# Residual edges of a down tile added at its end from a ScalarE copy, and residual loads issued from ScalarE's queue

## The chip, the cores and the metric

The program runs on the 8 cores of one Trainium2 chip, the same program on each core, with no exchange between the cores. Each core owns 1024 of the 8192 positions and all 2048 channels. The metric is the device time of the slowest core, in microseconds (us), as the median of the runs shown. The kernel before took 3049.1 us (three runs: 3043.02, 3049.1 and 3290.07).

## The reference, cut to what matters

One layer of an encoder. The two feed-forward blocks, at its start and near its end, are what the change touches:

```python
h = h + 0.5 * swiglu(rmsnorm(h, g1), w_gate, w_up, w_down)   # f1: 2048 -> 5632 -> 2048
n = rmsnorm(h); z = n @ W_in ...; h = h + m @ W_out          # two token mixers
h = h + 0.5 * swiglu(rmsnorm(h, g2), w_gate, w_up, w_down)   # f2: same shapes
h = h + sigmoid(rmsnorm(h) @ W_pg) * (p @ W_pp)
out = rmsnorm(h)

def swiglu(x, w_gate, w_up, w_down):
    return (silu(x @ w_gate) * (x @ w_up)) @ w_down
```

The mixer has a causal convolution of width 31, so each core also computes f1 for the 32 positions ahead of its own (the halo).

## The kernel before

**Layout.** Channels lie on the 128 partitions, positions on the free axis. A core's 1024 positions are two halves A and B of 512. In f1 the main products leave out the first 16 positions of each half (they run over 496), and these edges, 2 x 16 positions, are computed together with the 32 halo positions by separate small products of 64 columns.

**Slices.** The 5632 hidden channels are cut into three slices (16, 16 and 12 chunks of 128). For each slice the up products run first (gate and up, `strassen`, PE line 598), then a down stage. The down stages of slices 0 and 1 are the ones changed: each has 8 tiles, numbered q in a slice and n = 8i + q over both. There are four such stages, two in f1 and two in f2, with 16 tiles for each block. The third slice's down stage is of another kind and unchanged.

**A down tile.** It makes 256 output channels for both halves: four blocks of 128 channels x 512 positions, named (A,0), (A,1), (B,0), (B,1). It is one step of a Strassen-like scheme: 7 products (numbered 2, 5, 1, 4, 3, 7, 6 in the order of issue) of 8 matmuls each on PE (line 653), in place of 8 products. In f1 the halo product `dh` of the next tile stands behind product 5 (line 528, 32 matmuls of 64 columns). ScalarE copies product 2 out of its bank (`down_copy`, line 1024) before product 4 is added to that bank. VectorE makes the combinations P and Q, forms the weight sums of the next tile (lines 1313 to 1327), and adds half of each result to the residual (`residual`, line 1486).

**The window.** The residual h doesn't fit beside the operands, so it lies in DRAM (`hsp`; at first the input `xT`) and passes through two windows of four blocks, used by tiles in turn. A window's block is loaded (`win_in`, 256 KB), updated by VectorE, stored (`win_out`), and when that store has landed the block of tile n + 2 is loaded in its place. All these DMAs are issued by SyncE (`windows`, lines 2028 to 2050), in one order: store (A,1) and (B,0), wait for each to land and load its successor, then the same for (A,0) and (B,1). The weights come through GpSimd's queue (line 2008), one tile of 1024 KB for each down tile, into a ring of slots ahead of their use.

**The edges in f1.** VectorE begins each f1 down tile with `halo_down` (lines 1464 and 1466): it waits until all four blocks of the window have arrived, and adds the edges and the halo from PSUM. Only then come P and the rest. A store waits for its block's last addition (`h_ok`) and for the edges (`hh_ok`).

Of the kernel before, what the change touches and what calls it, by code (L numbers as in the profile page):

```python
# [38 lines left out]
class Marks:  # L39
# [11 lines left out]
    def ev(self, sem, event, frees=()):  # L51

        n = self.count.get(sem, 0) + 1
        self.count[sem] = n
        self.value[sem, event] = n
        for buf in frees:
            self.freed[buf] = (sem, n)
        return 1

    def at(self, sem, event):  # L60
        return self.value.get((sem, event), 1)
# [153 lines left out]
def build_nc():  # L215
# [275 lines left out]
    def wview(t):  # L491
        return ring[:, place[t], 0:nk_of(t) * 256].rearrange("p (k n) -> p k n", n=256)


    def pe_prog(e):
        tile = [0]
# [434 lines left out]
    def act_prog(e):  # L931
# [81 lines left out]
        def down_copy(s, i, q):  # L1013
# [9 lines left out]
            e.wait_ge(mm_ok, at(mm_ok, (s, "D", 2, n)))  # L1023
            e.activation(tP[u][:, lo:], ps[:, 4 * u, lo:], AF.Copy).then_inc(s4_ok, ev(s4_ok, (s, "D", n)))

        def ffn(s, nxt):
            halo = s == "f1"
            for i in range(3):
                for n, (x, j) in enumerate(glu_units(s, i)):
                    if x == H:  # L1030
                        silu_h(s, j)
                        continue
                    for fl in range(2):
                        silu(s, x, 2 * j + fl)
                        if s == "f1" and x == A and f_in(2 * j + fl):
                            lo, hi = f_in(2 * j + fl)
                            for dc in range(lo, hi):
                                if dc % 4 == 0:
                                    e.wait_ge(x_ld[B][dc // 4], 16)
                                square(s, B, dc)  # L1040
                            if hi == NDC:
                                std(s, B)
                js = pairs(s, i)
                if halo and i == 0:
                    silu_h(s, js[0])
                for j in js:
                    strassen(s, j, j + 1 if halo and j < js[-1] else None)
                if i < 2:
                    for q in range(8):
                        down_copy(s, i, q)  # L1050
                        if halo and q == 7:
                            silu_h(s, pairs(s, i + 1)[0])
            for x, q in down_units(2, halo):
                if x == H:
                    if q == 7:
                        e.wait_ge(hh_ok, at(hh_ok, (s, 2, 7)))
                        square_h(nxt)
                else:
                    for dc in (2 * q, 2 * q + 1):
                        if halo:  # L1060
# [157 lines left out]
    def dve_prog(e):  # L1218
# [239 lines left out]
        def halo_down(s, i, q, hd, c0):  # L1458
# [3 lines left out]
            for xx in (A, B):  # L1462
# [4 lines left out]
                                   hh[:, 2 * q:2 * q + 2, :], ALU.mult, ALU.add).then_inc(  # L1467
                hh_ok, ev(hh_ok, (s, i, q), [("bank", use)]))

        def down_strassen(s, i, q):  # L1470

            lo = HE if s == "f1" else 0
# [15 lines left out]
            def arrived(x, l):  # L1488
                v = hw_in[4 * u + 2 * x + l]
                e.wait_ge(v, 16 * at(v, (s, n, x, l)))  # L1490

            if s == "f1":
                for x in (A, B):
                    for l in range(2):
                        arrived(x, l)
                halo_down(s, i, q, w, 0)
            e.wait_ge(mm_ok, at(mm_ok, (s, "D", 5, n)))
            e.wait_ge(s4_ok, at(s4_ok, (s, "D", n)))
            e.tensor_tensor(P[:, lo:], P[:, lo:], ps[:, b + 1, lo:], ALU.add).then_inc(  # L1499
# [28 lines left out]
            if q == 7:  # L1528
# [6 lines left out]
            e.wait_ge(st_ok, at(st_ok, (s, "D", n, "p")))  # L1535
            residual(B, 1, P[:, lo:]).then_inc(
                st_ok, ev(st_ok, (s, "D", n, "h22"), [("tmp", (s, "DP", n)), ("tmp", (s, "DQ", n))]))
            following(1)
            if q == 7:
                next_pair(2, 1)  # L1540
# [473 lines left out]
    def sp_prog(e):  # L2014
# [7 lines left out]
        e.dma_start(out=hmask[:, :], in_=hmask_d).then_inc(cst, 16)  # L2022
        e.dma_start(out=dww[:, :, :], in_=dww_d.rearrange("p (c k) -> p c k", k=CW)).then_inc(cst, 16)

        def win_in(s, n, x, l):
            q, v = n % 8, hw_in[4 * (n % 2) + 2 * x + l]
            of = xTv[:, 2 * q + l, x * TN:x * TN + TN] if s == "f1" and n < 8 else hspv[:, x, 2 * q + l, :]
            e.dma_start(out=win(s, n % 2)[:, x, l, :], in_=of).then_inc(v, 16 * ev(v, (s, n, x, l)))  # L2028

        def win_out(s, n, x, l):  # L2030
            i, q, v = n // 8, n % 8, hw_out[4 * (n % 2) + 2 * x + l]
            e.wait_ge(h_ok, at(h_ok, (s, i, x, 2 * q + l)))
# [4 lines left out]

        def windows(s):

            e.wait_ge(xn_ok, at(xn_ok, (s, B, NDC - 1)))  # L2040
            for n in range(2):
                for x, l in ((A, 1), (B, 0), (A, 0), (B, 1)):
                    win_in(s, n, x, l)
            for n in range(16):
                for two in (((A, 1), (B, 0)), ((A, 0), (B, 1))):
                    for x, l in two:
                        win_out(s, n, x, l)
                    for x, l in two:
                        v = hw_out[4 * (n % 2) + 2 * x + l]
                        e.wait_ge(v, 16 * at(v, (s, n)))  # L2050
                        if n + 2 < 16:
                            win_in(s, n + 2, x, l)

        def resident(s, to, js):

# [150 lines left out]
```

## Time and profile before

| | value |
|---|---|
| median of three runs | 3049.1 us |
| the profiled execution | 3040.63 us |
| its span (slowest core) | 3039.1 us |
| spans of the eight cores | 3029.9 to 3039.1 us |
| PE busy | 96% |
| VectorE busy | 63% |
| ScalarE busy | 16% |
| mean granted clock of PE | 0.986 to 0.990 |

The profile's page counts busy time by engine; PE is TensorE's matmuls, DVE is VectorE, ACT ScalarE, POOL GpSimd, SP SyncE. Its shares are means over stages that differ, so each down stage is read by itself: in the trace the four of them are the only places with PE line 653, at 268 to 391, 593 to 714, 2230 to 2347 and 2541 to 2659 us.

### The profile page before, as it was taken

What the parts mean: (1) busy time and instruction counts of PE and PEld (TensorE: products, weight loads), DVE (VectorE), ACT (ScalarE), POOL (GpSimd) and SP (SyncE); (2) the same over time, 40 slices, a digit from 0 to 9 for tenths busy, and PEclk for the clock granted to TensorE, in tenths of its full rate; (3) what the DMA queues carried; (4) which work ended last, traced back from release to release, by engine and by line L of the source; (5) the groups of instructions that cost most, each with busy time, mean ns of one, the idle gap of its engine ahead of it and who ended that gap; (6) DMA issues with size and microseconds to landing.
All of it is one profiled execution on the core that took longest, in us unless ns stands there. A gap on an engine that the chain in (4) does not pass through costs nothing.

```text
span 3039.1 us, 49467 instructions; the slowest of 8 cores (3029.9 to 3039.1 us)
## 1 busy us (share of the span) xinstructions
PE 2909.8 (96%) x17753; PEld 1375.9 (45%) x17753; DVE 1912.6 (63%) x2983; ACT 479.6 (16%) x813; POOL 359.8 (12%) x453
## 2 busy tenths in 40 slices
PE   5999899989999999999999999999997999899997
PEld 2554355444544444444444444444443444344445
DVE  2477566866646887841788842256775777566467
ACT  2111011101112121030012030121100110011233
POOL 0000000000023031110022110220000000000431
PEclk9999999999999999999999999999999999999999
DMA  8545754476477768889859999855467646764643
GB/s 195 106 86 118 189 138 84 95 191 159 84 202 162 130 123 142 148 149 153 146 112 162 148 163 200 187 125 119 93 138 189 128 84 135 183 140 98 149 79 112
DMA packets 97517, 421.39 MB, mean 139 GB/s; under 512 B 12416, under 2 KB 16768, under 8 KB 58240
## 3 DMA queue, kind: packets, MB, share of 16 engines
q0 software_dynamic: 40880, 291.26, 54.1%
q1 hardware_dynamic: 56400, 126.97, 13.0%
q8 instruction: 148, 2.42, 0.3%
q14 instruction: 89, 0.73, 0.1%
HBM read 650.72 MB, written 58.72 MB: 233 GB/s over the span
## 4 chain that ended last, share of the span: by engine, by line
PE 76%; DMA 14%; DVE 5%; issue 3%; SPq 1%; ACT 0%; DVEq 0%; POOL 0%; POOLq 0%; ACTq 0%
PE ps L528 33%; PE ps L598 29%; PE ps L788 7%; DMA hsp<-h 6%; DMA hsp<-low 5%; PE ps L719 4%; DMA low<-xT 1%; PE ps L757 1%; DMA ring<-f1g 1%; DVE h L1226 1%; DMA h<-hsp 1%; DVE low L1226 1%; SPq L2028 1%; SPq L2035 0%; PE ps L653 0%
## 5 line engine op out<-in xcount | busy, mean ns | idle before, releaser
L528 PE MATMUL ps<-low,ring 128*128 128x512 bf16 (+1 forms) x4032 | 764.8, 348 | 2.8 <-DVE low L1715 2.8
L528 PEld LDWEIGHTS ps<-low,ring 128*128 128x128 bf16 x4032 | 347.5, 98 | 396.4 <-issue 16.2
L598 PE MATMUL ps<-low,ring 128*128 128x512 bf16 x1920 | 419.1, 379 | 2.1 <-DVE ring L1322 1.3
L598 PE MATMUL ps<-h,ring 128*128 128x496 bf16 x1824 | 388.4, 372 | 0.1
L1690 DVE SCALAR_TENSOR_TENSOR h<-low,dww_sb,h 128x512 f32<-128x512 bf16 x480 | 362.9, 820 | 0.0
L598 PEld LDWEIGHTS ps<-low,ring 128*128 128x128 bf16 x1920 | 187.5, 98 | 230.0 <-issue 4.9
L598 PEld LDWEIGHTS ps<-h,ring 128*128 128x128 bf16 x1824 | 177.0, 98 | 199.4 <-issue 1.3
L528 PE MATMUL ps<-h,ring 128*128 128x496 bf16 (+2 forms) x1024 | 203.5, 354 | 16.0 <-DVE h L1226 9.7
L653 PE MATMUL ps<-low,ring 128*128 128x496 bf16 x640 | 148.1, 385 | 30.0 <-DVE tmp L1499 28.0
L653 PE MATMUL ps<-h,ring 128*128 128x512 bf16 x640 | 147.1, 390 | 27.8 <-DVE ring L1322 26.9
L528 PEld LDWEIGHTS ps<-h,ring 128*128 128x128 bf16 x1024 | 100.7, 99 | 111.3 <-issue 24.2
L1920 POOL TENSOR_TENSOR rs<-rs,sq 128x512 f32<-128x512 f32 x105 | 126.0, 1200 | 200.2 <-ACT sq L949 197.0
L1765 DVE TENSOR_TENSOR tmp<-tmp,ps 128x512 f32<-128x512 f32 x32 | 22.0, 687 | 160.4 <-PE ps L788 160.4
L2008 POOL DMA_DIRECT2D ring<-win x96 | 51.8, 541 | 543.4 <-PE ps L528 382.7
L1381 DVE TENSOR_TENSOR tmp<-tmp,ps 128x512 f32<-128x512 f32 (+1 forms) x78 | 52.8, 678 | 97.5 <-PE ps L598 97.5
L528 PE MATMUL ps<-ring,low 128*128 128x512 bf16 x512 | 113.6, 379 | 0.0
L653 PEld LDWEIGHTS ps<-h,ring 128*128 128x128 bf16 x640 | 63.0, 100 | 111.5 <-issue 43.1
L788 PE MATMUL ps<-h,ring 128*128 128x512 bf16 x512 | 113.1, 379 | 0.0
L788 PE MATMUL ps<-low,ring 128*128 128x512 bf16 x512 | 112.8, 379 | 0.0
L653 PEld LDWEIGHTS ps<-low,ring 128*128 128x128 bf16 x640 | 61.3, 100 | 107.6 <-issue 48.5
L1124 ACT ACTIVATE tmp<-ps 128x512 f32<-128x512 f32 x64 | 37.8, 598 | 325.9 <-PE ps L528 325.8
L719 PE MATMUL ps<-h,ring 128*128 128x512 bf16 x384 | 83.2, 379 | 0.0
(194 smaller groups left out, 3163.2 us busy)
## 6 DMA issues: line engine op xcount, KB each, us to landing
ring<-win POOLq DMA_DIRECT2D x96, 1024.0 KB, 10.4
ring<-f1g POOLq DMA_DIRECT2D x22, 1024.0 KB, 11.5
ring<-f1u POOLq DMA_DIRECT2D x22, 1024.0 KB, 9.7
ring<-f2g POOLq DMA_DIRECT2D x22, 1024.0 KB, 12.1
ring<-f2u POOLq DMA_DIRECT2D x22, 1024.0 KB, 9.7
ring<-f1d POOLq DMA_DIRECT2D x16, 1024.0 KB, 10.4
hsp<-h SPq DMA_DIRECT2D x64, 256.0 KB, 7.2
hsp<-low SPq DMA_DIRECT2D x64, 256.0 KB, 6.4
```

Of the source, the lines that this page charges most:

```text
L528: ins = e.matmul(out, lhs(k), rhs(k), start=(first and k == 0), stop=(k == nk - 1), skip_group_check=True)
L598: ins = e.matmul(ps[:, b, lo:], w[:, k, :], xo[:, k, lo:], start=(k == 0 and m in (4, 3, 1, 6)), stop=(k == 7), skip_group_check=True)
L653: ins = e.matmul(ps[:, b, lo:], w[:, k, :], go[:, k, lo:], start=(k == 0 and m in (2, 5, 1, 7)), stop=(k == 7), skip_group_check=True)
L719: ins = e.matmul(ps[:, b, lo:], wt[:, k, l * 128:(l + 1) * 128], gbuf[:, k, x, lo:], start=(k == 0), stop=(k == nk - 1), skip_group_check= ...
L757: ins = e.matmul(ps[j * CR:(j + 1) * CR, CONV_BANKS[i], :], dg[p][rows, d, k, :], z_view(p, c)[rows, 2 + k:2 + k + TN], start=(k == 0), st ...
L788: ins = e.matmul(ps[:, b, :], wt[:, k, l * 128:(l + 1) * 128], src[:, k, :], start=(k == 0), stop=(k == NDC - 1), skip_group_check=True)
L1124: e.activation(tmp[:, i, :], ps[:, banks.where[use], :], AF.Sigmoid).then_inc(gate_ok, ev(gate_ok, use, [("bank", use)]))
L1226: e.scalar_tensor_tensor(xr(s, x, dc), hs[s][:, x, dc, :], vecs[:, vi, dc:dc + 1], rs[:, x, :], ALU.mult, ALU.mult).then_inc(xn_ok, ev(xn_ ...
L1381: e.tensor_tensor(tP[g][:, lo:], tP[g][:, lo:], ps[:, 2 + g, lo:], ALU.add).then_inc(st_ok, ev(st_ok, (s, j, "r", g)))
L1690: ins = e.scalar_tensor_tensor(R1[:, c, :], z[:, 2 + k:2 + k + TN], dww[:, c, k:k + 1], R1[:, c, :], ALU.mult, ALU.add)
L1920: e.tensor_tensor(rs[:, x, :], rs[:, x, :], sq[:, sqs.where.get((s, x, dc), 0), :], ALU.add).then_inc(sum_ok, ev(sum_ok, (s, x, dc), [("sq ...
L2008: e.dma_start(out=ring[:, place[t], 0:nk_of(t) * 256], in_=wd[name][j]).then_inc(w_ld[place[t]], 16)
```

## The change

The edges and the halo of an f1 tile are no longer added at the start of the tile. ScalarE copies `dh` out of PSUM (`down_h_copy`), and VectorE adds from that copy late in the tile, after both first additions to (B,1) (`halo_edges`), so that its wait for the four blocks is gone and the stores of the tile wait for this later step. SyncE issues stores alone. The loads are issued by ScalarE (`load_next`), one tile later in its own program, each behind a wait for the store of the same block; the loads of the first two tiles follow the first Strassen step of the block.

```diff
+        def down_h_copy(s, i, q):
+            use = (s, "dh", i, q)
+            k, freed = tmphs.take(use)
+            if freed:
+                e.wait_ge(freed[0], freed[1])
+            e.wait_ge(mm_ok, at(mm_ok, use))
+            e.activation(tmph[:, k, :], ps[:, banks.where.get(use, 0), 0:2 * HW], AF.Copy).then_inc(
+                s4_ok, ev(s4_ok, use, [("bank", use)]))
+        def load_next(s, n):
+            for x, l in ((A, 1), (B, 0), (A, 0), (B, 1)):
+                v = hw_out[4 * (n % 2) + 2 * x + l]
+                e.wait_ge(v, 16 * at(v, (s, n)))
+                win_in(e, s, n + 2, x, l)
...
+                    if j == LEAD[s]:
+                        e.wait_ge(xn_ok, at(xn_ok, (s, B, NDC - 1)))
...
+                        for n in range(2):
+                            for x, l in ((A, 1), (B, 0), (A, 0), (B, 1)):
+                                win_in(e, s, n, x, l)
                 if i < 2:
+                    if halo:
+                        down_h_copy(s, i, 0)
                     for q in range(8):
                         down_copy(s, i, q)
+                        if halo and q < 7:
+                            down_h_copy(s, i, q + 1)
+                        if 1 <= 8 * i + q < 15:
+                            load_next(s, 8 * i + q - 1)
...
+        def halo_edges(s, i, q, w):
+            use = (s, "dh", i, q)
+            e.wait_ge(s4_ok, at(s4_ok, use))
...
-            if s == "f1":
-                for x in (A, B):
-                    for l in range(2):
-                        arrived(x, l)
-                halo_down(s, i, q, w, 0)
...
             residual(B, 1, P[:, lo:]).then_inc(
                 st_ok, ev(st_ok, (s, "D", n, "h22"), [("tmp", (s, "DP", n)), ("tmp", (s, "DQ", n))]))
+            if s == "f1":
+                halo_edges(s, i, q, w)
...
-            for n in range(16):
-                for two in (((A, 1), (B, 0)), ((A, 0), (B, 1))):
-                    for x, l in two:
-                        win_out(s, n, x, l)
-                    for x, l in two:
-                        v = hw_out[4 * (n % 2) + 2 * x + l]
-                        e.wait_ge(v, 16 * at(v, (s, n)))
-                        if n + 2 < 16:
-                            win_in(s, n + 2, x, l)
+            for n in range(16):
+                for x, l in ((A, 1), (B, 0), (A, 0), (B, 1)):
+                    win_out(s, n, x, l)
+            for n in (14, 15):
+                for v in hw_out[4 * (n % 2):4 * (n % 2) + 4]:
+                    e.wait_ge(v, 16 * at(v, (s, n)))
```

**SyncE, tiles 0 to 2 of f1, before.** `hsp` is the residual in DRAM, `h` and `low` hold the two windows; a wait on hw_out is for a store to land.

```order
L2035 DMA hsp<-h 128x512 [waits h_ok,hh_ok] x2
L2028 DMA h<-xT 128x512 [waits hw_out1]
L2028 DMA h<-xT 128x512 [waits hw_out2]
L2035 DMA hsp<-h 128x512 [waits h_ok,hh_ok] x2
L2028 DMA h<-xT 128x512 [waits hw_out0]
L2028 DMA h<-xT 128x512 [waits hw_out3]
L2035 DMA hsp<-low 128x512 [waits h_ok,hh_ok] x2
L2028 DMA low<-xT 128x512 [waits hw_out5]
L2028 DMA low<-xT 128x512 [waits hw_out6]
```

The same place in the change:

```order
L2077 DMA hsp<-h 128x512 [waits h_ok,hh_ok] x4
L2077 DMA hsp<-low 128x512 [waits h_ok,hh_ok] x4
L2077 DMA hsp<-h 128x512 [waits h_ok,hh_ok] x4
L2077 DMA hsp<-low 128x512 [waits h_ok,hh_ok] x4
L2077 DMA hsp<-h 128x512 [waits h_ok,hh_ok] x4
```

The loads, and with them the waits for stores to land, are gone from SyncE; each row of stores now covers a whole tile.

**ScalarE, f1, down tiles 1 to 3 of the change.** Line 1030 is the copy of product 2 (`down_copy`), line 1039 the copy of `dh`, line 499 the load.

```order
L1030 ACTIVATE tmp<-ps 128x496 [waits g_ok,mm_ok]
L1039 ACTIVATE tmph<-ps 128x128 [waits hh_ok,mm_ok]
L499 DMA h<-xT 128x512 [waits hw_out1]
L499 DMA h<-xT 128x512 [waits hw_out2]
L499 DMA h<-xT 128x512 [waits hw_out0]
L499 DMA h<-xT 128x512 [waits hw_out3]
L1030 ACTIVATE tmp<-ps 128x496 [waits st_ok,mm_ok]
L1039 ACTIVATE tmph<-ps 128x128 [waits hh_ok,mm_ok]
L499 DMA low<-xT 128x512 [waits hw_out5]
L499 DMA low<-xT 128x512 [waits hw_out6]
L499 DMA low<-xT 128x512 [waits hw_out4]
```

Before, this place of ScalarE's program held only the copies of product 2:

```order
L1009 ACTIVATE tmp<-tmp 128x496 [waits st_ok]
L1011 ACTIVATE tmp<-tmp 128x496 [waits st_ok]
L1024 ACTIVATE tmp<-ps 128x496 [waits g_ok,mm_ok] x2
L1024 ACTIVATE tmp<-ps 128x496 [waits st_ok,mm_ok] x6
L983 ACTIVATE tmph<-ps 128x128 [waits g_ok,mm_ok]
```

Between one tile's copies and the next stand four loads with a wait each, for the stores of the tile before.

**VectorE, one f1 down tile, before** (line 1464: edges, 1466: halo, 1486: residual, 1313 to 1327: weight sums of the next tile):

```order
L1464 SCALAR_TENSOR_TENSOR low<-ps,low 128x2x16 [waits hw_in4,hw_in5,hw_in6,hw_in7,mm_ok]
L1464 SCALAR_TENSOR_TENSOR low<-ps,low 128x2x16
L1466 SCALAR_TENSOR_TENSOR hh<-ps,hh 128x64
L1499 TENSOR_TENSOR tmp<-tmp,ps 128x496 [waits mm_ok,s4_ok]
L1317 TENSOR_TENSOR Cc<-ring 128x1024 [waits w_ld2,mm_ok]
...
L1486 SCALAR_TENSOR_TENSOR low<-ps,low 128x496 [waits mm_ok,st_ok]
L1486 SCALAR_TENSOR_TENSOR low<-tmp,low 128x496 [waits hw_in7,st_ok]
L1313 TENSOR_TENSOR ring<-ring 128x1024 [waits w_ld2,mm_ok]
L1486 SCALAR_TENSOR_TENSOR low<-ps,low 128x496 [waits mm_ok,st_ok]
```

And in the change (1515: edges, 1517: halo, 1536: residual; the other line numbers are 38 to 50 higher):

```order
L1365 TENSOR_TENSOR ring<-ring 128x8x128 [waits w_ld2,ws_ok,mm_ok]
L1536 SCALAR_TENSOR_TENSOR low<-ps,low 128x496 [waits mm_ok,st_ok]
L1536 SCALAR_TENSOR_TENSOR low<-tmp,low 128x496 [waits hw_in7,st_ok]
L1515 SCALAR_TENSOR_TENSOR low<-tmph,low 128x2x16 [waits s4_ok]
L1515 SCALAR_TENSOR_TENSOR low<-tmph,low 128x2x16
L1517 SCALAR_TENSOR_TENSOR hh<-tmph,hh 128x64
L1351 TENSOR_TENSOR ring<-ring 128x1024 [waits w_ld2,mm_ok]
L1536 SCALAR_TENSOR_TENSOR low<-ps,low 128x496 [waits mm_ok,st_ok]
L1544 TENSOR_TENSOR tmp<-tmp,ps 128x496 [waits mm_ok,s4_ok]
```

The three small additions went from the head of the tile, where they waited for the window's four loads, to a place with two big operations left behind them.

## Rows read from the trace of the kernel before

**Rows 1.** The page, section 1: engine, busy us and share, instructions

```profile
PE 2909.8 (96%) x17753; PEld 1375.9 (45%) x17753; DVE 1912.6 (63%) x2983; ACT 479.6 (16%) x813; POOL 359.8 (12%) x453
```

**Rows 2.** Stretches, first to last line-653 matmul: length, busy (count), clock, DMA share, GB/s

```profile
267.76:391.48 123.72, 109.24 (x738) 52.89 (x737) 77.63 (x151) 5.58 (x10) 4.22 (x8) 0.94 0.73 177
592.94:714.19 121.25, 105.75 (x738) 51.63 (x737) 77.37 (x151) 5.58 (x10) 4.23 (x8) 0.99 0.72 177
2229.71:2346.57 116.86, 100.15 (x450) 43.76 (x449) 76.59 (x125) 5.41 (x9) 4.24 (x8) 0.96 0.72 173
2540.88:2658.96 118.08, 102.61 (x450) 44.23 (x449) 76.69 (x125) 5.41 (x9) 4.24 (x8) 0.94 0.73 172
```

**Rows 3.** Timeline of PE, f1 slice 0: start us, us, instructions [idle before]

```profile
280.66 3.51 PE L653 MATMUL ps<-low,ring 128*128 128x496 bf16 x16
...
293.55 3.51 PE L653 MATMUL ps<-low,ring 128*128 128x496 bf16 x16
...
353.57 3.24 PE L653 MATMUL ps<-low,ring 128*128 128x496 bf16 x8 [2.80 <-DVE tmp L1499]
```

**Rows 4.** Timeline of PE, f2 slice 0

```profile
2242.43 8.79 PE L653 MATMUL ps<-h,ring 128*128 128x512 bf16 x40
...
2254.70 8.79 PE L653 MATMUL ps<-h,ring 128*128 128x512 bf16 x40
...
2301.57 10.69 PE L653 MATMUL ps<-h,ring 128*128 128x512 bf16 x40 [8.81 <-DVE ring L1322]
```

**Rows 5.** Waits of VectorE and PE, f1 slice 0 (264 to 400): us, times, longest

```profile
DVE h L1464 <- DMA h<-xT: 20.3, 3, 7.3
DVE low L1464 <- DMA low<-xT: 19.9, 3, 7.1
...
PE ps L653 <- DVE tmp L1499: 14.2, 6, 3.1
```

**Rows 6.** The same waits, f2 slice 0 (2222 to 2358)

```profile
DVE low L1486 <- DMA low<-hsp: 11.8, 2, 8.7
...
PE ps L653 <- DVE ring L1322: 13.3, 3, 8.8
```

**Rows 7.** Timeline of VectorE, f1 slice 0

```profile
289.21 0.66 DVE L1486 SCALAR_TENSOR_TENSOR low<-ps,low 128x496 f32<-128x496 f32 x1
...
295.69 0.66 DVE L1486 SCALAR_TENSOR_TENSOR low<-ps,low 128x496 f32<-128x496 f32 x1
...
335.47 0.29 DVE L1464 SCALAR_TENSOR_TENSOR h<-ps,h 128x32 f32<-128x32 f32 x2 [7.32 <-DMA h<-xT]
```

**Rows 8.** Timeline of SyncE's queue, f1 slice 0: start and length of a group of issues

```profile
293.82 0.87 SPq L2035 DMA_DIRECT2D hsp<-low  x2
303.22 0.81 SPq L2028 DMA_DIRECT2D low<-xT  x2
304.18 1.11 SPq L2035 DMA_DIRECT2D hsp<-low  x2
310.02 1.24 SPq L2028 DMA_DIRECT2D low<-xT  x2
```

**Rows 9.** Timeline of SyncE's queue, f2 slice 0

```profile
2325.35 0.85 SPq L2035 DMA_DIRECT2D hsp<-h  x2
2338.20 0.80 SPq L2028 DMA_DIRECT2D h<-hsp  x2
```

**Rows 10.** Timeline of ScalarE, f1 slice 0

```profile
295.48 0.58 ACT L1024 ACTIVATE tmp<-ps 128x496 f32<-128x496 f32 x1 [12.31 <-PE ps L653]
```

**Rows 11.** DMA of 262 to 400 in 40 slices of 3.45 us; issues, KB, us to landing

```profile
DMA  9930399198943999349990799719998299973999
GB/s 180 218 71 0 86 164 221 66 252 154 248 186 59 302 193 292 68 75 322 192 306 25 132 281 220 273 23 253 169 211 257 29 295 152 196 265 37 303 215 277
...
hsp<-h SPq DMA_DIRECT2D x16, 256.0 KB, 7.1
...
ring<-f1d POOLq DMA_DIRECT2D x3, 1024.0 KB, 10.2
```

More of the change, by code:

```diff
@@ L492, in wview, with win_in @@
         return ring[:, place[t], 0:nk_of(t) * 256].rearrange("p (k n) -> p k n", n=256)
+    def win_in(e, s, n, x, l):
+        q, v = n % 8, hw_in[4 * (n % 2) + 2 * x + l]
+        of = xTv[:, 2 * q + l, x * TN:x * TN + TN] if s == "f1" and n < 8 else hspv[:, x, 2 * q + l, :]
+        e.dma_start(out=win(s, n % 2)[:, x, l, :], in_=of).then_inc(v, 16 * ev(v, (s, n, x, l)))
     def pe_prog(e):
@@ L1047, in ffn @@
                     strassen(s, j, j + 1 if halo and j < js[-1] else None)
+                    if j == LEAD[s]:
+                        e.wait_ge(xn_ok, at(xn_ok, (s, B, NDC - 1)))
+                        if s == "f2":
+                            for x in (A, B):
+                                for q in range(4):
+                                    e.wait_ge(h_sp[x][q], 32)
+                        for n in range(2):
+                            for x, l in ((A, 1), (B, 0), (A, 0), (B, 1)):
+                                win_in(e, s, n, x, l)
                 if i < 2:
+                    if halo:
+                        down_h_copy(s, i, 0)
                     for q in range(8):
                         down_copy(s, i, q)
+                        if halo and q < 7:
+                            down_h_copy(s, i, q + 1)
+                        if 1 <= 8 * i + q < 15:
+                            load_next(s, 8 * i + q - 1)
                         if halo and q == 7:
@@ L1468, in halo_down @@
                 hh_ok, ev(hh_ok, (s, i, q), [("bank", use)]))
+        def halo_edges(s, i, q, w):
+            use = (s, "dh", i, q)
+            e.wait_ge(s4_ok, at(s4_ok, use))
+            down = tmph[:, tmphs.where.get(use, 0), :].rearrange("p (k n) -> p k n", n=HW)
+            for x in (A, B):
+                e0 = HN + x * HE
+                e.scalar_tensor_tensor(w[:, x, 0:2, 0:HE], down[:, :, e0:e0 + HE], 0.5, w[:, x, 0:2, 0:HE],
+                                       ALU.mult, ALU.add)
+            e.scalar_tensor_tensor(hh[:, 2 * q:2 * q + 2, :], down[:, :, 0:HN], 0.5, hh[:, 2 * q:2 * q + 2, :],
+                                   ALU.mult, ALU.add).then_inc(hh_ok, ev(hh_ok, (s, i, q), [("tmph", use)]))
         def down_strassen(s, i, q):
@@ L2023, in sp_prog @@
         e.dma_start(out=dww[:, :, :], in_=dww_d.rearrange("p (c k) -> p c k", k=CW)).then_inc(cst, 16)
[L2025 to L2028, printed above, removed]
         def win_out(s, n, x, l):
@@ L2038, in windows @@
         def windows(s):
-            e.wait_ge(xn_ok, at(xn_ok, (s, B, NDC - 1)))
-            for n in range(2):
+            for n in range(16):
                 for x, l in ((A, 1), (B, 0), (A, 0), (B, 1)):
-                    win_in(s, n, x, l)
-            for n in range(16):
-                for two in (((A, 1), (B, 0)), ((A, 0), (B, 1))):
-                    for x, l in two:
-                        win_out(s, n, x, l)
-                    for x, l in two:
-                        v = hw_out[4 * (n % 2) + 2 * x + l]
-                        e.wait_ge(v, 16 * at(v, (s, n)))
-                        if n + 2 < 16:
-                            win_in(s, n + 2, x, l)
+                    win_out(s, n, x, l)
+            for n in (14, 15):
+                for v in hw_out[4 * (n % 2):4 * (n % 2) + 4]:
+                    e.wait_ge(v, 16 * at(v, (s, n)))
         def resident(s, to, js):
```

## The prediction, made before the changed kernel ran

> **What bounds the kernel now.** I read the views in this order: the page's busy times, the waits of PE, the stretches of the down stages, then the timelines of PE, VectorE and SyncE's queue inside them. PE is busy 96% of the span [rows 1], so only what lets it idle or run slowly can be won back. Each of the four down stages is one such place. From its first to its last line-653 matmul a stage takes 123.72, 121.25, 116.86 and 118.08 us [rows 2], together 479.9 us.
>
> What they would take unstalled, the timelines say. In f1, tile 1 begins at 280.66 and tile 2 at 293.55, with no wait between: 12.89 us for a tile [rows 3]. Eight are 103.1; the last tile carries an up step's halo product, 64 matmuls of 64 columns in place of 32, and by their columns (2048 more, where half of a 3.51 us group of sixteen, 8 x 496 columns, takes 1.76) that is 0.9 us, so 104.1 us for the stage. In f2, tiles follow each other at 2242.43 and 2254.70 where nothing waits [rows 4]: 12.27 us, 98.2 for eight. Four stages are 2 x 104.1 + 2 x 98.2 = 404.6 us. **The excess is 479.9 - 404.6 = 75.3 us**, 19.6, 17.2, 18.7 and 19.9 by stage. It is all that a change to the feeding of these stages can give.
>
> Who is late there: in f1 slice 0 PE waits six times for VectorE's P (line 1499), 14.2 us. VectorE waits six times for a load, 20.3 us for the `h` window and 19.9 for the `low` one [rows 5], and it does so at line 1464, the edges at the head of the tile, 7.32 us at one of them [rows 7]. The granted clock of that stretch is 0.94 [rows 2], and after a wait of 2.80 us eight matmuls take 3.24 us where sixteen take 3.51 [rows 3]: that is the lower level, 1.2 GHz, after PE stood still, so a wait costs more than its length. In f2 PE waits 13.3 us for a weight sum (line 1322), 8.8 of it at once [rows 4, 6]; VectorE stands before it at line 1486 for a load, up to 8.7 us [rows 6]. So the chain is one: load late, VectorE late, PE idle, PE slow.
>
> Why the load is late: SyncE stores two blocks, waits for them, loads two, and only then stores the other two. In f1 a pair of stores goes out at 293.82, its loads at 303.22 (9.4 us), the second pair of stores at 304.18 and its loads at 310.02 [rows 8]: the last load of tile 3 is issued 16.2 us after the first store of tile 1. In f2 a pair needs up to 12.85 us (2325.35 to 2338.20) [rows 9]. These are latencies in series. The 16 DMA engines are busy 0.72 or 0.73 of the stages [rows 2].
>
> **Part 1, edges and halo moved (f1).** The three small operations stay: two of together 0.29 us [rows 7], and a third that I cost as much. They now read SBUF, not PSUM; I cost the difference at nothing, since VectorE is busy 77.6 of 123.7 us [rows 2]. What goes is the need for all four blocks at the tile's head. The first is now needed at its own residual, at 289.21 in a tile that began at 280.66, +8.6 us [rows 3, 7]. What is late next is the store: all of a tile's stores wait for the edges. In tile 1 the last residual begins at 295.69 [rows 7]; the edges come one weight sum earlier and the stores would go out at about 295.6, +15.0, where the first pair went out earlier before. The path from store to need is then 12.89 x 2 + 8.6 - 15.0 = 19.4 us for (A,1). Four stores and four loads must fit. By landing times of 7.1 us for a store [rows 11], and as much for a load, that is 14.2 us, inside it. Added on ScalarE: 16 copies of 128 elements, 0.58 us each at most (the price of a 496-element copy [rows 10]), 9 us over two stages in each of which ScalarE is busy 5.6 us of some 120 [rows 2]. It is hidden by the 12 us of each tile in which ScalarE waits for PE [rows 10]; without that cover it would cost those 9 us.
>
> **Part 2, loads from ScalarE's queue, stores alone on SyncE.** 128 loads move. In SyncE's queue two issues take 0.81 us [rows 8], 0.41 each; on ScalarE nothing before shows one, so I bound it by 0.41 and by a whole copy, 0.58: per tile 4 x 0.41 = 1.6 us, at most 2.3, in 12. I take 0.41, the same kind of instruction. The eight first loads (3.3 us) stand between ScalarE's last Silu of the first Strassen step and its next copy, which PE needs some 7 us later (four products of 1.76, half of the 3.51 of [rows 3]): nothing. On SyncE the stores of (A,0) and (B,1) lose their wait for a round trip: in f2 each store follows its own residual, and (A,1) has 2 x 12.27 = 24.5 us from its residual to its next use, against 14.2. This is what removes the f2 waits, where the edges play no part.
>
> What is queued behind a waiting ScalarE: the copy of product 2 of tile n + 2, behind the waits for the stores of tile n. In f1 these go out at +15.0 to +16.2. PE needs the copy before product 4 of tile n + 2, which follows products 2, 5 and 1 (5.3 us) and the halo product (some 1.2): the copy must begin by about 25.8 + 5.9 = +31 to +32. So the last store has **about 14 us to land** before PE waits. In f2, by the same count without a halo product, the last store goes out near +13 and the copy is due at about +29: 16 us.
>
> **The sum.** 75.3 us of excess, less what remains. Between both ends: nothing comes back (0, if the loads stay as late), or all (75.3). The nearest rows are f1's tile 1 and f2's tile 1, which ran without waiting because their loads were early: they lie at the upper end. I leave 1 us a stage for its first and last tile, 4 in all: **-71 us**. The profiled execution took 3040.63 us, so the next would take about 2969. The median shown is 3049.1, 8.5 higher, its fastest run 3043.02; I add 5 us: **2974 us**.
>
> **Rivals.**
> - **The DMA engines become the bound.** A tile moves 1.05 MB of weights and 8 blocks of 0.26 MB, 3.15 MB. At 177 GB/s with 0.73 busy a full set of engines carries 242 GB/s; 3.15 MB take 13.0 us, more than f1's 12.89 and f2's 12.27. At that rate 16 x 0.1 + 16 x 0.7 = 13 us of the 71 are lost again: 2987. If a third stream of packets costs a tenth of the rate, a tile takes 14.3 us, 55 us are lost, and it is about 3029. Against it: slices of 3.45 us reach 302 to 322 GB/s [rows 11], a weight tile can be late by several tiles, and the 16 engines dip to 0.2 and 0.3 between the 9s [rows 11]. For it: a tile's 10.2 us for its weights [rows 11] overlap the new stores.
> - **Latency stays; only issue time is saved.** If moving loads to another queue does not let them overlap the stores, the loads land as late as now and VectorE waits at line 1486 in both blocks. Then only issue time comes off: 4 x 0.41 us a tile, and 24 tiles wait (six of eight in four stages), 39 us if all of it stood ahead of what is waited for; half of it does, since SyncE issues the four loads in two pairs, so 20 us: 3026 with the 5 us for the median, and 3045 if none of it is on the path. The Trainium skill, DMA: Bandwidth & Descriptors, Issuing engines are not separate DMA queues, says that DMAs issued by different engines run on the same 16 engines and interleave, so that issuing from several saves only the sequencer's issue time. By that rule alone the gain is this rival's. The rows speak against it as the whole story here: what is in series before is not the transfers but SyncE's waits between them [rows 8].
> - **Slower: ScalarE is held by the stores.** If the four stores of an f1 tile land one after another at 7.1 us each [rows 11], the last lands 28.4 us after issue, 14 beyond the slack above. The copy for tile n + 2 is 14 us late against tile n, 7 us a tile; six of eight tiles in four stages make 168 us against the 75 of excess that go: 3040.6 + 168 - 75 + 5 = 3138, and more if the clock falls in the waits. It costs something from 14 us of landing on. It is slower than before where a tile loses over 75.3 / 24 = 3.1 us, from about 20 us of landing on. Against it: two stores that went out together landed together within 9.4 and 5.8 us [rows 8], 15.2 in series, and the weights overlapped only one pair; four at once should need less.
>
> **Chances.** Forecast 0.70; the DMA bound 0.15, two thirds of it below 3010; only issue time 0.07; held ScalarE 0.05; something unseen 0.03. A change of 2%, 61 us here, is about what a measurement of this kernel can tell from none, so faster means under 2988. The forecast's own bounds are 2961 (all the excess, nothing added for the median, and 4 us less for the scatter of runs) and 2988 (4 us more left in each stage, or the DMA bound at its mildest), nearly all of it faster; of the rivals only a little is. Faster 0.68, within 2% 0.27, slower 0.05. The range reaches from the forecast's lower end over two thirds of the DMA bound: 2961 to 3010, which leaves out 0.05 + 0.07 + 0.05 + 0.03 = 0.20.
>
> **What the changed profile would show.** If right: the four stages at 104 to 106 us (f1) and 98 to 101 (f2); no wait of VectorE for a load in them, PE's waits there under 2 us a stage against 14.2; clock 0.99 or 1.00 in them; DMA share up to 0.85 to 0.95, since the same bytes go in less time. ScalarE would wait for stores (line 499) without anyone waiting for its copy. If the DMA bound holds: share 0.97 or more and VectorE waiting for loads in the later tiles of f2 first. If only issue time: VectorE's waits at the residual line as long as before. If ScalarE is held: PE or VectorE waiting for line 1030. Wrong would be any stage over 110 us, or a gain outside these four stages of more than 5 us, which no step above provides.

## The result and the profile after

The changed kernel takes 2975.76 us (median of four runs: 2971.11, 3081.3, 2974.97, 2976.54). Its ratio to the kernel before is **0.9768, 95% interval 0.9746 to 0.979**, so it is 2.3% faster. Of the four runs of before beside it (3290.07, 3043.02, 3049.1 and 3554.23, median 3169.59) the two long ones are disturbed, as is the 3081.3 of the change, in which four cores had a clock of 0.95 to 0.96, and every ratio here leaves such runs out. The profiled execution took 2971.11 us against 3040.63, that is -69.5.

| | before | after |
|---|---|---|
| profiled execution | 3040.63 | 2971.11 |
| its span (slowest core) | 3039.1 | 2969.6 |
| spans of the eight cores | 3029.9 to 3039.1 | 2960.8 to 2969.6 |
| PE busy share | 96% | 98% |
| mean granted clock of PE | 0.986 to 0.990 | 0.991 to 0.995 |
| the four stages, slowest core | 479.9 | 411.9 |
| the four stages, mean of eight cores | 478.2 | 412.7 |

The page's section 1 after, beside [rows 1]:

```profile
PE 2895.3 (98%) x17753; PEld 1376.4 (46%) x17753; DVE 1914.3 (64%) x2983; ACT 482.6 (16%) x829; POOL 360.3 (12%) x453
```

Sixteen more ScalarE operations (829 against 813), and PE 14.5 us less busy with the same matmuls, which is clock. The four down stages (PE line 659 now), read as in [rows 2]: stretch and length, busy us (count) of PE, PEld, DVE, ACT and POOL, clock, DMA share, GB/s:

```profile
270.13:374.32 104.19, 103.40 (x738) 51.81 (x737) 78.28 (x149) 7.30 (x17) 4.23 (x8) 1.00 0.86 209
575.57:680.96 105.39, 103.39 (x738) 51.81 (x737) 78.64 (x149) 7.57 (x18) 4.23 (x8) 1.00 0.87 217
2193.68:2294.15 100.47, 98.09 (x450) 43.37 (x449) 77.49 (x127) 5.41 (x9) 4.23 (x8) 1.00 0.90 216
2487.37:2589.26 101.89, 98.09 (x450) 43.31 (x449) 77.61 (x127) 5.41 (x9) 4.23 (x8) 1.00 0.93 225
```

The stages lost 19.5, 15.9, 16.4 and 16.2 us, **68.0 of the 69.5** of the span. The clock in them is 1.00, and the DMA share has risen from 0.72 or 0.73 to 0.86 to 0.93. PE's busy time is at the stage's own length but for 0.8 to 3.8 us. Outside the stages little moved: on the core shown the first stage starts 2.4 us later (270.13 against 267.76), and the gaps between stages are 0.2, 2.8 and 1.1 us shorter. The later start is no cost of the change: over the eight cores the mean start is 264.3 us after and 264.8 before, and the cores of one execution differ by 9 to 10 us.

All waits of PE from the first stage to the last, in us, times and longest (line 1360 is the weight sum, line 1544 makes P):

```profile
PE ps L659 <- DVE ring L1360: 7.0, 7, 1.8
...
PE ps L659 <- DVE tmp L1544: 0.7, 2, 0.4
```

PE waits 7.7 us for VectorE in all four stages; before, it was 14.2 us for P in the first stage alone [rows 5] and 13.3 for a weight sum in the third [rows 6]. VectorE's waits for loads are gone in the first stage and add up to 1.0 us in the second. In the third and the fourth they are:

```profile
DVE h L1536 <- DMA h<-hsp: 1.6, 2, 0.8
...
DVE h L1536 <- DMA h<-hsp: 1.8, 3, 0.7
DVE low L1536 <- DMA low<-hsp: 1.1, 1, 1.1
```

SyncE's queue and ScalarE in f1 slice 0, timelines as in [rows 8, 10] (start, length, instructions, idle time before):

```profile
297.96 3.51 SPq L2077 DMA_DIRECT2D hsp<-low  x4
310.85 1.96 SPq L2077 DMA_DIRECT2D hsp<-h  x4
```

```profile
297.85 0.58 ACT L1030 ACTIVATE tmp<-ps 128x496 f32<-128x496 f32 x1 [10.01 <-PE ps L659]
300.46 0.28 ACT L1039 ACTIVATE tmph<-ps 128x128 f32<-128x128 f32 x1 [2.02 <-PE ps L534]
305.07 2.19 ACTq L499 DMA_DIRECT2D low<-xT  x4
```

A tile's four stores go out together every 12.89 us, PE's own pace. The loads begin 7.1 us behind the first of them (305.07 - 297.96). ScalarE is done with a tile's loads before PE's next product 2 is: what its copy waited for last, after 10.01 us without work, is PE and no store. Landing times in this stage (KB of each, median us from issue to landing):

```profile
hsp<-h SPq DMA_DIRECT2D x16, 256.0 KB, 7.8
...
h<-xT ACTq DMA_DIRECT2D x12, 256.0 KB, 9.8
hsp<-low SPq DMA_DIRECT2D x12, 256.0 KB, 7.9
low<-xT ACTq DMA_DIRECT2D x12, 256.0 KB, 11.1
```

### The profile page after: what moved, and what is told of

Its sections match the earlier page's. It is cut to its first block, busy times and chain, and to the rows that moved or that the text cites. A ratio compares the mean times of both kernels' runs of the same rounds, so it can differ in the third digit from the quotient of the medians.

```text
span 2969.6 us, 49459 instructions; the slowest of 8 cores (2960.8 to 2969.6 us)
## 1 busy us (share of the span) xinstructions
PE 2895.3 (98%) x17753; PEld 1376.4 (46%) x17753; DVE 1914.3 (64%) x2983; ACT 482.6 (16%) x829; POOL 360.3 (12%) x453
## 4 chain that ended last, share of the span: by engine, by line
PE 88%; DMA 5%; DVE 4%; issue 2%; ACT 0%; POOL 0%; SPq 0%; DVEq 0%; POOLq 0%; ACTq 0%
PE ps L534 34%; PE ps L604 31%; PE ps L659 9%; PE ps L794 7%; PE ps L725 4%; DMA h<-hsp 1%; DMA low<-xT 1%; PE ps L763 1%; DMA hsp<-h 1%; DMA ring<-f1g 1%; DVE h L1264 1%; DVE low L1264 1%; DMA low<-hsp 0%; DMA hsp<-low 0%; DMA ring<-f1u 0%
## 5 line engine op out<-in xcount | busy, mean ns | idle before, releaser
L659 PE MATMUL ps<-h,ring 128*128 128x512 bf16 x640 | 141.0, 379 | 6.2 <-DVE ring L1360 5.2
L659 PE MATMUL ps<-low,ring 128*128 128x496 bf16 x640 | 139.1, 372 | 2.8 <-DVE ring L1360 1.8
L794 PE MATMUL ps<-h,ring 128*128 128x512 bf16 x512 | 113.1, 379 | 0.0
L725 PE MATMUL ps<-h,ring 128*128 128x512 bf16 x384 | 83.2, 379 | 0.0
## 6 DMA issues: line engine op xcount, KB each, us to landing
ring<-f2g POOLq DMA_DIRECT2D x22, 1024.0 KB, 12.4
ring<-f1d POOLq DMA_DIRECT2D x16, 1024.0 KB, 10.9
```

The source lines that it names most:

```text
L659: ins = e.matmul(ps[:, b, lo:], w[:, k, :], go[:, k, lo:], start=(k == 0 and m in (2, 5, 1, 7)), stop=(k == 7), skip_group_check=True)
L725: ins = e.matmul(ps[:, b, lo:], wt[:, k, l * 128:(l + 1) * 128], gbuf[:, k, x, lo:], start=(k == 0), stop=(k == nk - 1), skip_group_check= ...
L794: ins = e.matmul(ps[:, b, :], wt[:, k, l * 128:(l + 1) * 128], src[:, k, :], start=(k == 0), stop=(k == NDC - 1), skip_group_check=True)
```

## The experiments

The change does three things at once: it moves the edges to the tile's end, it moves the loads to ScalarE's queue, and it puts **four stores ahead of the first wait for a landing** where there were two. The runs take these apart. Stage lengths are means over the eight cores of the profiled execution, in us; f1 and f2 stand for two stages each. Each ratio is to runs of before taken beside that kernel, not to the 3049.1 of the first row.

| kernel | stores before a wait | loads on | edges at | f1 | f2 | four stages | median us | ratio, 95% |
|---|---|---|---|---|---|---|---|---|
| before | 2 | SyncE | head | 243.8 | 234.3 | 478.2 | 3049.1 | 1 |
| e1_edges_only | 2 | SyncE | end | 241.5 | 236.8 | 478.2 | 3059.37 | 1.0022 [1.0009, 1.0034] |
| e6_stores_in_pairs | 2 | ScalarE | end | 243.4 | 238.5 | 481.8 | 3048.16 | 0.9997 [0.9985, 1.0009] |
| e7_four_stores_head | 4 | SyncE | head | 223.5 | 206.4 | 429.9 | 3002.12 | 0.9847 [0.9815, 0.9879] |
| e2_queue_only | 4 | ScalarE | head | 228.3 | 202.5 | 430.7 | 2993.38 | 0.9831 [0.9801, 0.986] |
| e3_one_queue_four | 4 | SyncE | end | 208.6 | 203.9 | 412.4 | 2970.81 | 0.9759 [0.973, 0.9787] |
| the change | 4 | ScalarE | end | 209.2 | 203.5 | 412.7 | 2975.76 | 0.9768 [0.9746, 0.979] |

**e1_edges_only.** The edges as in the change; SyncE's program as before.

```diff
-                        if 1 <= 8 * i + q < 15:
-                            load_next(s, 8 * i + q - 1)
...
+                for two in (((A, 1), (B, 0)), ((A, 0), (B, 1))):
+                    for x, l in two:
+                        win_out(s, n, x, l)
+                    for x, l in two:
+                        v = hw_out[4 * (n % 2) + 2 * x + l]
+                        e.wait_ge(v, 16 * at(v, (s, n)))
+                        if n + 2 < 16:
+                            win_in(e, s, n + 2, x, l)
```

> Part 1 alone: edges added late from the ScalarE copy, loads back on SyncE in the old order (two stores, two waits and loads, two stores, two waits and loads). Theory (waits in series make the loads late, and the edges at the tile's head set the date by which all four must be there in f1): f2 stages stay at 117 and 118 us; in f1 the first need moves from +3 to +8.6 us of the tile, the last to about +13, while stores start at +15 and the serial chain ends near +37 of a 25.8 + 11 us budget, so f1 stages fall to 106 to 112 us; total about 3015. Rival (late stores eat what the late need gives, so the edges alone bring nothing): f1 stages at 118 us or more, total 3040.

Measured: nothing comes back; the four stages take 478.2 us as before. The timeline of SyncE's queue in f1 slice 0 (slowest core), first stores of tile 2 and of tile 6:

```profile
315.28 0.84 SPq L2066 DMA_DIRECT2D hsp<-h  x2
321.56 5.82 SPq L499 DMA_DIRECT2D h<-xT  x2
327.55 0.81 SPq L2066 DMA_DIRECT2D hsp<-h  x2
331.99 0.86 SPq L499 DMA_DIRECT2D h<-xT  x2
...
386.64 0.97 SPq L2066 DMA_DIRECT2D hsp<-h  x2
```

Four tiles of SyncE's program take 386.64 - 315.28 = 71.4 us, 17.8 each, where PE wants a tile every 12.89 [rows 3]. What SyncE's queue waits for between those two:

```profile
SPq L2081 <- DMA hsp<-low: 27.3, 7, 10.4
SPq L2081 <- DMA hsp<-h: 27.2, 7, 10.1
```

54.5 of the 71.4 us are landings, and none is a wait for VectorE: the stores are ready when SyncE gets to them. Before, the same count is (377.71 - 311.41)/4 = 16.6 us a tile, in this timeline, with what the queue waited for between the two:

```profile
311.41 0.84 SPq L2035 DMA_DIRECT2D hsp<-h  x2
...
377.71 0.98 SPq L2035 DMA_DIRECT2D hsp<-h  x2
```

```profile
SPq L2050 <- DMA hsp<-low: 25.2, 6, 8.4
SPq L2050 <- DMA hsp<-h: 24.7, 7, 7.3
```

There too only landings hold it, 49.9 of 66.3 us. So SyncE's program was the slowest loop of the stage: two landings in series for each tile, 7.1 us each [rows 11] or 14.2 together, against PE's 12.89. Needing a load later in the tile shortens no loop. f1 is 2.3 us shorter than before and f2, where the edges play no part, 2.5 longer, so the 2.3 is no more than two executions differ by. The 106 to 112 us expected of an f1 stage were wrong (120.6 and 120.9), and the rival had it: the edges' place alone brings nothing that can be told.

**e2_queue_only.** The change with the edges back at the tile's head.

```diff
+            if s == "f1":
+                for x in (A, B):
+                    for l in range(2):
+                        arrived(x, l)
+                halo_down(s, i, q, w, 0)
...
-            if s == "f1":
-                halo_edges(s, i, q, w)
```

> Part 2 alone: loads from ScalarE's queue, stores alone on SyncE, edges again at the head of the tile from PSUM. Theory: f2 stages as in the full change (100 to 102 us); in f1 the four loads are due near +28.5 us but land near +32 to +34, 2 to 3 us a tile over six tiles, so f1 stages at 112 to 120 us; total about 2990 to 3005. Rival (the edges' place is of no weight, the queue does it all): f1 stages at 104 to 106 and the total at 2971 to 2977.

Measured: f2, where the edges play no part, has all its gain (202.5 against 203.5). f1 has 15.5 of its 34.6 us. In f1 VectorE waits at the head again (waits of f1 slice 0, slowest core):

```profile
DVE low L1498 <- DMA low<-xT: 13.8, 2, 7.0
...
PE ps L659 <- DVE tmp L1545: 5.5, 3, 2.9
```

Once the order of stores is mended, the place of the edges is worth the other 19.1 us.

**e3_one_queue_four.** e1 with one line changed: all four stores, then the four waits and loads, all on SyncE. ScalarE issues no load.

```diff
-                for two in (((A, 1), (B, 0)), ((A, 0), (B, 1))):
+                for two in (((A, 1), (B, 0), (A, 0), (B, 1)),):
```

> Everything on SyncE's queue, but all four stores of a tile go out before the first wait for a landing; then the four waits and loads. Edges late as in the change. Theory (it is the order of the waits, not a second queue): stages within 2 us of the full change in f1 and within 4 us in f2, where the next tile's first store can stand behind the last wait; total 2971 to 2985. Rival (a second queue is what lets loads overlap stores): f2 stages near 117 and the total above 3005.

Measured: 2970.81 us, as fast as the whole change. The stages of slice 0 in f1 and in f2 (slowest core), and SyncE's queue in f1:

```profile
269.31:373.60 104.29, 103.39 (x738) 51.82 (x737) 78.37 (x149) 7.57 (x18) 4.22 (x8) 1.00 0.83 206
2192.92:2294.51 101.59, 98.41 (x450) 43.23 (x449) 76.64 (x125) 5.41 (x9) 4.24 (x8) 1.00 0.88 209
```

```profile
297.15 3.42 SPq L2066 DMA_DIRECT2D hsp<-low  x4
303.78 2.59 SPq L499 DMA_DIRECT2D low<-xT  x4
310.05 2.71 SPq L2066 DMA_DIRECT2D hsp<-h  x4
```

The stores of two tiles stand 12.90 us apart (297.15, 310.05): one landing for each tile, and SyncE now waits for VectorE (waits of its queue from 297 to 362):

```profile
SPq L2065 <- DVE hh L1506: 12.1, 6, 5.6
```

The second queue carries none of the gain. The rule quoted in the prediction (the Trainium skill, DMA: Bandwidth & Descriptors, Issuing engines are not separate DMA queues: another issuing engine saves only issue time) agrees with this pair of runs, 412.4 and 412.7 us in the stages, whose difference is below what they can tell. The change as a whole gains more than issue time because it also reorders the waits.

**e6_stores_in_pairs.** The other way round: loads on ScalarE, edges at the end, but SyncE waits after each pair of stores.

```diff
-                for x, l in ((A, 1), (B, 0), (A, 0), (B, 1)):
-                    win_out(s, n, x, l)
...
+                for two in (((A, 1), (B, 0)), ((A, 0), (B, 1))):
+                    for x, l in two:
+                        win_out(s, n, x, l)
+                    for x, l in two:
+                        v = hw_out[4 * (n % 2) + 2 * x + l]
+                        e.wait_ge(v, 16 * at(v, (s, n)))
...
```

> The full change, but SyncE again waits for the first two stores of a tile to land before it issues the other two; the loads stay on ScalarE. Theory (a wait between the two pairs of stores is what makes blocks late, on whatever queue the loads are): f1 stages back at 115 to 130 us, since ScalarE is also held by the later landing, f2 stages at 108 to 118; total 3020 to 3060. Rival (what counts is that the loads are on a queue of their own): stages at 104 to 107 and 100 to 104, total 2971 to 2980.

Measured: 0.9997, back at the time of before, with two of the change's three edits in place. The f1 stages take 123.1 and 120.3 us, as expected; the f2 stages, at 119.8 and 118.7, are a little over the expected 118. But the waits are others (f1 slice 0, slowest core):

```profile
ACT tmp L1030 <- DMA hsp<-low: 52.4, 3, 17.6
DVE tmp L1544 <- ACT tmp L1030: 23.2, 5, 7.1
ACT tmp L1030 <- DMA hsp<-h: 23.1, 2, 12.4
...
PE ps L659 <- ACT tmp L1030: 10.8, 3, 3.8
```

No wait of VectorE for a load is left. The late stores now hold ScalarE, whose copy PE and VectorE need; PE runs this stage at a mean clock of 0.94, as before. This is the rival of the held ScalarE, at the price of the whole gain.

**e7_four_stores_head.** e3 with the edges at the head, to see whether e2's reading depends on the queue. The edit is e2's, made in e3.

> One queue, four stores ahead of the first wait, and the edges at the head of the tile from PSUM as before: the kernel before with the order of SyncE's program as the only change. Theory (order of the waits first, the edges' place second): f1 stages as with the queue change alone, 111 to 118 us, f2 stages at 101 to 104; total 2985 to 3000. Rival (the edges' place counts only because loads moved to ScalarE): f1 stages at 104 to 106, total under 2980.

Measured: 429.9 us in the stages, e2's 430.7. The median of 3002.12 is 2 us over the expected range, since on the slowest core the first f2 stage took 110.9 us; the eight cores' mean there is 104.7. In f1 slice 0 (slowest core):

```profile
DVE h L1487 <- DMA h<-xT: 18.3, 3, 6.4
...
PE ps L659 <- DVE tmp L1534: 6.8, 3, 2.6
```

Seven of the eight combinations of the three edits are now measured (what is missing is pairs of stores, loads on ScalarE, edges at the head): the order is worth 48.3 us with the edges at the head (478.2 to 429.9) and 65.8 with them at the end (478.2 to 412.4). The edges are worth 0.0 with the old order and 17.5 with the new (429.9 to 412.4). The queue is worth -0.8 (429.9 to 430.7) and -0.3 (412.4 to 412.7). By block the first of these is 4.8 us lost in f1 and 3.9 won in f2, from one execution of each kernel, and no further run says whether that is more than scatter.

**e4_loads_before_copy.** To price a held ScalarE: the change with `load_next` one step earlier in ScalarE's program, ahead of the tile's copy, so that the copy of tile n stands behind the stores of tile n - 1.

```diff
                     for q in range(8):
+                        if 1 <= 8 * i + q < 15:
+                            load_next(s, 8 * i + q - 1)
                         down_copy(s, i, q)
...
-                        if 1 <= 8 * i + q < 15:
-                            load_next(s, 8 * i + q - 1)
```

> The full change with the loads of a tile put ahead of ScalarE's copy of product 2 in place of behind it: ScalarE then waits for the last stores to land before a copy that PE needs at about +5 us of the tile. It measures the price of a held ScalarE. If the four stores land some 8 to 9 us after issue: each of about seven tiles a stage is 4 to 6 us late, stages of 130 to 145 us, total 3070 to 3130, PE waiting for the sum behind the copy. If stores landed within 4 us: no change from the full change.

Measured: ratio 1.0368 [1.0322, 1.0413], and 595.8 us in the stages. The first one, its waits, and one tile of it on PE:

```profile
267.89:420.17 152.28, 118.30 (x738) 55.35 (x737) 79.31 (x150) 6.80 (x18) 4.22 (x8) 0.87 0.61 150
```

```profile
ACT tmp L1030 <- DMA hsp<-h: 74.7, 4, 19.6
...
PE ps L659 <- ACT tmp L1030: 33.7, 7, 6.6
```

```profile
310.81 6.45 PE L659 MATMUL ps<-low,ring 128*128 128x496 bf16 x16 [4.60 <-ACT tmp L1030]
```

The stage is 48.1 us longer than the change's. PE's waits are 33.7 of it; the rest, 118.30 - 103.40 = 14.9, is the same matmuls at a mean clock of 0.87: a group of sixteen takes 6.45 us behind a wait of 4.60, where it takes 3.51 unstalled [rows 3]. The 130 to 145 us expected of a stage counted the waits and not the clock: the four take 145.0 to 153.4 (mean of cores), and the run 3155 us in place of 3070 to 3130. So the safety of the change hangs on one position in ScalarE's program.

**e5_half_loads.** What are the 7 us that the change leaves? From tile 2 on, each load leaves out the second half of its columns, so the output is not the reference's.

```diff
-        e.dma_start(out=win(s, n % 2)[:, x, l, :], in_=of).then_inc(v, 16 * ev(v, (s, n, x, l)))
+        to, c = win(s, n % 2)[:, x, l, :], TN if n < 2 else TN // 2
+        e.dma_start(out=to[:, 0:c], in_=of[:, 0:c]).then_inc(v, 16 * ev(v, (s, n, x, l)))
```

> The full change with each load from tile 2 on cut to its first 256 of 512 columns (the other columns of the residual are not fetched, so the output is not the reference's); stores and weights whole. It asks what the last 7 us of excess in the four stages are. Theory (loads land just late, since the 16 DMA engines are 0.86 to 0.93 busy there): stages at 104.1, 104.1, 98.4 and 98.4 us within 0.5, no wait of VectorE for a load. Rival (VectorE's own chain, or the first and last tiles): f2 stages stay at 100.5 and 101.9.

Measured (one run, 2963.03 us): stages of 104.0, 104.0, 98.6 and 98.6 us on all cores, 405.3 together, beside the 404.6 that the prediction worked out as unstalled. The DMA load of the steady tiles shows why. First the change, then e5, 61 us of f2 slice 0 each, on core 1 of both; the last two numbers are the DMA share and GB/s:

```profile
2219.00:2280.00 61.00, 59.03 (x273) 26.13 (x271) 43.92 (x73) 2.99 (x5) 2.64 (x5) 1.00 0.99 240
```

```profile
2209.00:2270.00 61.00, 60.87 (x280) 26.85 (x279) 45.53 (x76) 2.98 (x5) 2.64 (x5) 1.00 0.89 219
```

The change runs with its 16 DMA engines **0.99 busy** in the middle of an f2 stage, and loads there land 11.5 to 12.4 us after their issue (median). With a quarter of the residual's bytes gone the share is 0.89 (0.86 to 0.95 on the eight cores), and PE's waits are gone too, but for 0.4 us in an f2 stage (core 0). What the change leaves in f2 is the DMA engines' load.

**e8_f1_sync_f2_scalar.** e3's order in f1 and the change's in f2, in search of a version better than both.

```diff
+            if s == "f1":
+                for n in range(16):
+                    for two in (((A, 1), (B, 0), (A, 0), (B, 1)),):
...
+                return
```

> A version to beat both: f1 with loads on SyncE, four stores ahead of the waits (its stages were 104.3 and 104.0 us), f2 with loads on ScalarE (100.5 and 101.9). Theory: both stages keep those lengths, total within 3 us of the full change, not to be told from it. Rival: ScalarE free in f1 brings more, total under 2965.

Measured: 0.9761 [0.9742, 0.978], with 414.5 us in the stages. It can't be told from the change, which differs from it in f1's queue, or from e3, which differs in f2's.

**e9_quarter_weights.** The kernel before, its program and order untouched, but each feed-forward weight transfer after a slot's first brings only the first 1024 of up to 4096 columns, so the output is not the reference's.

```diff
-            e.dma_start(out=ring[:, place[t], 0:nk_of(t) * 256], in_=wd[name][j]).then_inc(w_ld[place[t]], 16)
+            c = 1024 if turn[t] > 1 and name[:2] in ("f1", "f2") else nk_of(t) * 256
+            e.dma_start(out=ring[:, place[t], 0:c], in_=wd[name][j][:, 0:c]).then_inc(w_ld[place[t]], 16)
```

> The kernel before, with every weight tile of f1 and f2 after a slot's first cut to its first 1024 of 4096 columns (the rest of the slot keeps old weights, so the output is not the reference's). SyncE's order of pairs and waits is unchanged. It asks why a store of 256 KB took 7 to 13 us to land. Theory (the weights' packets share the 16 DMA engines with the stores, so each step of the serial chain is long): landings fall to 2 to 4 us, the chain of four such steps fits in a tile, and the stages fall to 104 to 107 and 98.6 to 101 us. Rival (a fixed latency of each step): landings stay at 6 to 7 us and the stages at 115 or more.

Measured (one run, 2959.61 us): the slowest core's stages take 104.0, 104.4, 98.6 and 98.6 us. The first of them, its landings, and a wait of SyncE's queue from 285 to 360:

```profile
265.69:369.70 104.01, 103.41 (x738) 51.75 (x737) 78.48 (x152) 5.57 (x10) 4.22 (x8) 1.00 0.60 165
```

```profile
hsp<-h SPq DMA_DIRECT2D x16, 256.0 KB, 3.2
...
h<-xT SPq DMA_DIRECT2D x12, 256.0 KB, 3.1
```

```profile
SPq L2033 <- DVE h L1486: 10.9, 6, 2.2
```

The order of before, with edges at the head, costs nothing when a landing takes 3.2 us in place of 7.1 [rows 11]: two in series are 6.4 us, inside 12.89, and SyncE now waits for VectorE, as it did at no point of the 66.3 us read from before. The serial loop became the bound because the weights share the DMA engines and stretch each landing. The store and the load are the same 256 KB in both.

## Why the prediction was right or wrong

**The bound and its size: right.** All of the gain lies in the four stages, 68.0 of 69.5 us, and e5 and e9 reach 405.3 and 405.6 us in them, where the unstalled time was put at 404.6.

**Part 1, edges and halo moved: the step that failed.** It counted a path for one tile, from its store to the need two tiles later, and took what shortens the path for a gain. The bound was not that path but SyncE's loop, at 16.6 us a tile before. The prediction had read "latencies in series" off the same rows, and one tile's stores and loads alone filled 16.2 us there, more than PE's 12.89; what it did not ask is how often that loop must turn. e1 removed the need at the head and gained nothing. Only with the new order do the edges count, 17.5 to 19.1 us, all in f1. The issue time of the stores, at +15.0 us in the tile, was right: the tile begins at 283.03 and the stores go out at 297.96, +14.9. The copies of `dh` take 0.28 us against a bound of 0.58.

**Part 2, loads from ScalarE's queue: right for the order, wrong for the queue.** That the stores of (A,0) and (B,1) lose their wait for a round trip is what carries the gain. But the part ties it to the moved loads, and they are not needed for it: e3 has the same order on SyncE alone and is as fast. The issues are hidden on ScalarE. The 2.19 us of a group of four includes waits for landings between its loads; where nothing is waited for, at the first loads, four take 1.89 us on ScalarE and 1.75 to 1.85 on SyncE (e3), 0.44 to 0.47 each against the 0.41 taken:

```profile
173.70 1.89 ACTq L499 DMA_DIRECT2D low<-xT  x4
```

**The landing times: too small.** A load was put at 7.1 us like a store. In the change a store takes 7.8 or 7.9 and a load 9.8 to 11.1 in f1 slice 0, 17.6 to 19.0 us together against the path of 19.4. In f2 it is 9.2 to 10.1 and 10.9 to 12.5, for one window together 21.0 to 21.7 against 24.5. By these medians they fit, with a margin of 0.4 to 3.5 us and not of 5 to 10.

**The sum: its total near, its terms not.** 4 us were left for the four stages, 1 us each; 7.3 stayed (0.1, 1.3, 2.3, 3.7). That term was sized by the first and last tiles, and e5 shows that it is the DMA engines' load in the middle of f2. The difference was put at -71 us and measured -69.5, the profiled execution at about 2969 and measured 2971.11. It came out so because the change holds the one edit that counts, four stores ahead of the first wait, beside the two to which the prediction gave the gain; that the total is near is in part luck. The base did not hold either, as a median of few runs: 3049.1 was the middle one of three, and with the fourth beside them the median is 3169.59, against which the same 2974 would be a gain of 6.2%. For the kernel itself 3049.1 was sound: the runs of before beside the experiments have medians of 3048.38 and 3050.23, and against 3049.1 the forecast is a gain of 2.5%, where the ratio says 2.3%. The difference of the two profiled executions needs no such base.

**The signs.** Stages at 104 to 106 us in f1, a clock of 0.99 or 1.00, a DMA share of 0.85 to 0.95 and ScalarE's copy held by no store were right. In f2 two signs were missed: the last stage took 101.9 us and not at most 101, and PE still waited 2.1 and 3.8 us, VectorE for loads 1.6 and 2.9, where under 2 and none were expected.

**The rivals.** *The DMA engines become the bound* has come true in part: in f2 the share is 0.99 in the steady tiles, and the two f2 stages keep 7.1 us over their 196.4 (mean of cores), where its milder form put 11.2. *Latency stays* was wrong for the change, but its second half is e6: other queue, old waits, nothing gained. *ScalarE is held* did not happen at a store's landing of 7.8 to 10 us. Its count of about 14 us of room is borne out by e4, which takes a tile's 12.89 away and leaves 1.1: its stores take 6.1 us to land in that stage (median), so the copy would be 5.0 late, and PE waited 33.7 in seven tiles, 4.8 each. The slack was so the right quantity to watch; what the rival left unpriced is the clock, 14.9 us on top.

**What stays open.** e8, the change and e3 differ by less than can be measured, so which of the two queues is better for the loads, in f1 or in f2, isn't settled.

## What to carry to other kernels

When a queue's program stores, waits for the landing and loads, count its landings in series for each tile and multiply by the landing time under the stage's own DMA load; compare that with the tile's compute. Here it was longer, and neither a later need (e1) nor another queue (e6) helped, only fewer waits in series (e3, e7) or shorter landings (e9). Test each of several edits made together with and without the others, since here one was worth 0 or 17.5 us, by the order it ran under. Before moving DMA issues and their waits to a compute engine, find the next instruction behind them that TensorE needs and count the room: a position one tile earlier turned -2.3% into +3.7%.

## What the runs showed of the hardware

- The same 256 KB transfer lands in 3.2 us with a quarter of the weight bytes beside it, in 7.1 with all of them and the old order, and loads in 11 to 12.5 at a DMA share of 0.9 and more. A landing time goes with the traffic beside the transfer, not with its size alone.
- The mean of 240 GB/s at a share of 0.99 is not what single moments show: in the change, slices of 1.5 us of the same stretch lie between 125 and 406 GB/s. Here is that row (core 1), of 2219 to 2280 us in 40 slices:

```profile
GB/s 253 205 234 184 286 304 152 306 171 169 179 239 236 390 349 125 150 156 162 146 185 376 406 372 195 165 167 184 156 258 367 402 267 153 150 200 210 257 398 336
```

- A wait of TensorE of 4.60 us was followed by sixteen matmuls in 6.45 us in place of 3.51, so waits of 33.7 us in e4 cost 48.1, at a mean clock of 0.87 in that stage.
